# Turning x and the attention weights by VectorE's 32-by-32 block transposes instead of on TensorE

## What was changed

The convolution's tiles are taken in the order x, B, C (before: B, C, x). VectorE transposes each x tile in 32-by-32 blocks, so that sixteen copies must put the blocks in their place: six on ScalarE, ten on GpSimd. The softmax weights are treated likewise in each token tile, with sixteen smaller copies. The value product of a token tile is issued in the next one. TensorE takes z's first tile ahead of B's transpose.

```diff
+        def block_move(i, j):
+            to = x_tok[32 * j:32 * j + 32, :, :].rearrange("p t (f i r) -> p i f t r", f=4, i=4)[:, i]
+            of = zg[32 * i:32 * i + 32, :, :].rearrange("p f (t j r) -> p j f t r", t=NT, j=4)[:, j]
+            return to, of
+        p_blk = turned[:, 0, :].rearrange("p (h k) -> p h k", h=QH)
+        def p_move(i, j):
+            return pT[32 * j:32 * j + 32, :, 32 * i:32 * i + 32], p_blk[32 * i:32 * i + 32, :, 32 * j:32 * j + 32]
+        ACT_MOVES = ((0, 0), (0, 1), (0, 2), (0, 3), (1, 0), (1, 1))
+        POOL_MOVES = tuple((i, j) for i in range(4) for j in range(4) if (i, j) not in ACT_MOVES)
...
 # GpSimd, a group
+                pool.wait_ge(s["blocks_ok"], 4 * (G + 1))
+                for i, j in POOL_MOVES:
+                    to, of = block_move(i, j)
+                    pool.tensor_copy(to, of).then_inc(s["moved_pool"], 1)
...
+                def move_p(t):
+                    T = G * NT + t
+                    pool.wait_ge(s["p_blocks"], T + 1)
+                    pool.wait_ge(s["o_mm"], T)
+                    for i, j in POOL_MOVES:
+                        to, of = p_move(i, j)
+                        pool.tensor_copy(to, of).then_inc(s["p_pool"], 1)
...
                     (xdtd, as before)
+                    move_p(t)
                     (c_dec, as before)
...
 # ScalarE, a group
-                tok(0)
-                tok(1)
-                skip_x(0)
+                for i, j in ACT_MOVES[0:3]:
+                    move_x(i, j)
                 tanh(5)
+                for i, j in ACT_MOVES[3:]:
+                    move_x(i, j)
+                turned_b()
                 gains(0, 0)
                 gains(0, 1)
...
 # ScalarE, a token tile
+                    softmax_exp()
                     if t == 0:
                         tanh_gate(0)
-                        for f in range(2, 5):
-                            tok(f)
-                    softmax_exp()
-                    if t == 0:
                         hi_next(5)
-                        for f in range(1, 4):
-                            skip_x(f)
...
+                    move_p()
+                    if t == 0:
+                        skip_x(3)
+                    if t < NT - 1:
+                        tanh_gate(t + 1)
+                        if t:
+                            values_out(t - 1)
+                        gains(t + 1, 0)
+                        gains(t + 1, 1)
...
 # VectorE
+                def transpose_blocks(f):
+                    dve.wait_ge(s["silu_ok"], G * 6 + f + 1)
+                    dve.transpose(zg[:, f, :], conv[:, f, :]).then_inc(s["blocks_ok"], 1)
...
+                    def transpose_p():
+                        dve.wait_ge(s["p_act"], T)
+                        dve.wait_ge(s["p_pool"], len(POOL_MOVES) * T)
+                        dve.wait_ge(s["p_ok"], T + 1)
+                        dve.transpose(p_blk.rearrange("p h k -> p (h k)"), probs[:, :, :].rearrange("p h k -> p (h k)")).then_inc(s["p_blocks"], 1)
...
                     maximum()
                     if t == 0:
+                        times_dt(t)
                         dve.wait_ge(s["cbm_ok"], G + 1)
                     masked_gains()
-                    if t < 2:
+                    if t == 1:
                         times_dt(t)
                     divide()
+                    transpose_p()
                     if t == 0:
                         gate(0)
                         lo_next(5)
...
 # TensorE
-                tok(0)
-                tok(1)
+                z_tile(0)
+                turn_b()
                 (C B^T)
-                z_tile(0)
...
                 (scores of tile t)
-                    if t == 0:
-                        for f in range(2, 5):
-                            tok(f)
                     if t < NT - 1:
                         z_tile(t + 1)
+                        if t:
+                            weigh_values(G, t - 1)
                         (state product)
-                        turn_p(G, t)
                         if t:
                             from_state(G, t)
                         diagonal(G, t)
-                        weigh_values(G, t)
```

More of the change, by code:

```diff
@@ L171, in hybrid_block @@
             "tab_rep", "tab_mm", "tab_sb", "tab_out", "tab_in", "swap_ok", "cos_ok", "v_raw", "vT_mm", "v_ok",
-            "qkT_mm", "qkT_sb", "conv_mm", "tapped", "conv_ok", "tanhed", "silu_ok", "tok_mm", "tok_sb",
+            "qkT_mm", "qkT_sb", "conv_mm", "tapped", "conv_ok", "tanhed", "silu_ok", "tok_mm", "tok_sb", "blocks_ok", "moved_act", "moved_pool",
             "rows_ok", "rows_out", "sums_in", "grow_in", "fell", "lexp", "grown", "skip_ok", "cb_mm", "cbm_ok", "s_mm", "smx", "sexp", "p_ok", "z_mm", "ztanh", "zg_ok",
-            "m_ok", "pT_mm", "pT_sb", "off_mm", "scaled", "y_mm", "y_done", "xdt_ok", "xdtd_ok", "st_mm", "st_ok", "gated", "squared", "sq_ok",
+            "m_ok", "p_blocks", "p_act", "p_pool", "off_mm", "scaled", "y_mm", "y_done", "xdt_ok", "xdtd_ok", "st_mm", "st_ok", "gated", "squared", "sq_ok",
             "norm_mm", "mean_ok", "means_out", "means_in", "root_ok", "roots_out", "roots_in", "yn_ok", "o_mm", "o_sb",
@@ L203, in tile_done @@
                 eng.wait_ge(s["blk_done"], G * PER_G + (3 + f // 2))
-        TOK_BANK = (2, 1, 3, 7, 6)
         H_TURNED = (1, 3, 4, 5)
@@ L216, in conv_col @@
         def conv_col(G, f):
-            return G + INNER // P if f == 0 else G + (INNER + STATE_W) // P if f == 1 else G * 4 + f - 2
+            return G * 4 + f if f < 4 else G + (INNER if f == 4 else INNER + STATE_W) // P
         def group_heads(G):
@@ L291, in spread_roots @@
                 sp.wait_ge(s["mean_ok"], g + 1)
-                sp.dma_start(mean_scr[g], conv[0:P:32, 4, 0:P]).then_inc(s["means_out"], 16)
+                sp.dma_start(mean_scr[g], conv[0:P:32, 5, 0:P]).then_inc(s["means_out"], 16)
                 sp.wait_ge(s["means_out"], 16 * (g + 1))
@@ L298, in spread_roots @@
                 sp.wait_ge(s["roots_out"], 16 * (g + 1))
-                sp.dma_start(conv[:, 3, :], root_scr[g].rearrange("p t -> (p t)").partition_broadcast(P)).then_inc(s["roots_in"], 16)
+                sp.dma_start(conv[:, 4, :], root_scr[g].rearrange("p t -> (p t)").partition_broadcast(P)).then_inc(s["roots_in"], 16)
             v = raw[0][:, 0:4 * QKV0].rearrange("p (k n) -> p k n", k=4)
@@ L315, in _ @@
                 n = PER_G * g
-                v = raw[(n + 2) % 2].rearrange("p (k n) -> p k n", k=KD)
-                put(n + 2, [(v[:, :, 0:P], rows_of(w_in, 0, KD, C_B + g * P, P)),
-                            (v[:, :, P:2 * P], rows_of(w_in, 0, KD, C_C + g * P, P))])
[L319 to L324, removed]
+                for r in range(2):
+                    put(n + 2 + r, [(wide((n + 2 + r) % 2), rows_of(w_in, 0, KD, C_X + g * XW + 256 * r, 256))])
+                if g:
+                    spread_sums(g, 0)
+                    sp.wait_ge(s["off_mm"], g * (NT - 1))
+                    sp.dma_start(tables, tab_scr).then_inc(s["tab_in"], 16)
+                v = wide((n + 4) % 2)
+                put(n + 4, [(v[:, :, 0:P], rows_of(w_in, 0, KD, C_B + g * P, P)),
+                            (v[:, :, P:2 * P], rows_of(w_in, 0, KD, C_C + g * P, P))])
                 if g == 0:
@@ L464, in group @@
                     root_y(G - 1)
-                view = lambda b: b[:, :].rearrange("p (h d) -> p h d", h=SH)
+                pool.wait_ge(s["blocks_ok"], 4 * (G + 1))
+                pool.wait_ge(s["tab_out"], 16)
+                for i, j in POOL_MOVES:
+                    to, of = block_move(i, j)
+                    pool.tensor_copy(to, of).then_inc(s["moved_pool"], 1)
+                view = lambda b: b[:, :].rearrange("p (h d) -> p h d", h=SH)
+                def move_p(t):
[5 more added lines that the diff above has]
+                        pool.tensor_copy(to, of).then_inc(s["p_pool"], 1)
                 for t in range(NT - 1):
@@ L473, in group @@
                                        ALU.mult).then_inc(s["xdtd_ok"], 1)
+                    pool.wait_ge(s["xdtd_ok"], G * (NT - 1) + t + 1)
+                    move_p(t)
+                    pool.wait_ge(s["p_pool"], len(POOL_MOVES) * (T + 1))
                     pool.wait_ge(s["grow_in"], 16 * (G * (NT - 1) + t + 1))
-                    pool.wait_ge(s["silu_ok"], G * 6 + 2)
+                    pool.wait_ge(s["silu_ok"], G * 6 + 6)
                     if t:
@@ L484, in group @@
                     pool.tensor_tensor(c_dec[:, :, :], grow_bc[:, :, :],
-                                       conv[:, 1, (t + 1) * P:(t + 2) * P].unsqueeze(1).to_broadcast([P, SH, P]),
+                                       conv[:, 5, (t + 1) * P:(t + 2) * P].unsqueeze(1).to_broadcast([P, SH, P]),
                                        ALU.mult).then_inc(s["grown"], 1)
+                pool.wait_ge(s["grown"], (G + 1) * (NT - 1))
+                move_p(NT - 1)
```

(118 more changed lines are left out.)

## The program it belongs to

```python
u = rmsnorm(h, mix_pre_norm)
q, k, v, z, xbc, dt_raw, g_a, g_b = split(u @ w_in)
xbc = silu(causal_dwconv(xbc))            # x | B | C
probs = softmax([q k^T / 8, sink])        # window of two 64-token chunks
out = probs @ v                           # sums over keys: probs must have keys on partitions
xdt = x * dt                              # tokens on partitions; the conv left features there
y = (C B^T * decay) @ xdt + C @ state + x * d_skip
state = decay * state + B^T (xdt * decay_to_end)
y = rmsnorm_group(y * silu(z))
h = h + rmsnorm((sig(g_a) * (out @ w_attn_out) + sig(g_b) * (y @ w_ssd_out)) @ w_out)
h = h + rmsnorm(ffn(rmsnorm(h)))
```

## Baseline

| | before |
|---|---|
| time, median of 3 | 1024.55 us (1024.27 to 1024.71) |
| profiled execution's own time | 1024.24 us |
| its span in the trace | 1022.2 us |
| TensorE matmul busy | 1013.4 us, 99% |
| VectorE busy | 626.8 us, 61% |
| ScalarE busy | 474.3 us, 46% |
| GpSimd busy | 87.3 us, 9% |
| VectorE, 70 to 390 us (the groups' part) | 260.35 of 320 us |
| chain that ended last | TensorE 95% of the span |

### Profiler output for the unedited kernel

How to read it: one execution, slowest core, us unless ns; L and a number is a source line. 1 busy time by engine, 2 the same in 40 slices (tenths; PEclk the granted TensorE clock), 3 DMA queues, 4 the chain that set the end, 5 groups by cost and what they waited for, 6 DMA issues and landing times.

```text
span 1022.2 us, 13492 instructions
## 1 busy us (share of the span) xinstructions
PE 1013.4 (99%) x5191; PEld 842.9 (82%) x5191; DVE 626.8 (61%) x837; ACT 474.3 (46%) x817; POOL 87.3 (9%) x132
## 2 busy tenths in 40 slices
PE   9999999999999999999999999999999999999997
PEld 8888788878888888888888888898888888888886
DVE  6778897888779789443222243776666666732114
ACT  6667756764766577332221232644344344331121
POOL 7003000300120030000000030300000000000001
PEclk9999999999999999999999999999999999999999
DMA  7443541535244332332323425332233233232312
GB/s 210 135 134 113 170 116 54 154 124 144 93 151 110 122 124 83 109 108 88 118 83 122 151 97 167 80 83 82 82 100 105 82 109 97 83 123 83 124 42 83
DMA packets 119226, 113.36 MB, mean 111 GB/s; under 512 B 13999, under 2 KB 108811, under 8 KB 119179
## 3 DMA queue, kind: packets, MB, share of 16 engines
q1 hardware_dynamic: 119179, 112.72, 35.8%
HBM read 109.94 MB, written 2.77 MB: 110 GB/s over the span
## 4 chain that ended last, share of the span: by engine, by line
PE 95%; ACT 1%; DMA 1%; DVE 1%; SPq 1%; issue 0%; POOL 0%; DVEq 0%; POOLq 0%; ACTq 0%
PE ps L1449 22%; PE ps L1451 22%; PE ps L1450 22%; PE ps L1457 5%; PE ps L1458 5%; PE ps L1456 5%; PE ps L1577 3%; PE ps L1646 2%; PE ps L1780 2%; PE ps L1647 2%; PE ps L1648 2%; PE ps L1793 1%; PE ps L1741 1%; PE ps L1613 1%; PE ps L1594 1%; DMA raw<-in_w_up_dram 1%
## 5 line engine op out<-in xcount | busy, mean ns | idle before, releaser
L958 DVE TENSOR_TENSOR wlo<-raw,whi 128x2048 fp32r<-128x2048 f32 (+2 forms) x82 | 184.0, 2244 | 199.4 <-ACT whi L522 199.3
L1449 PE MATMUL ps<-uhi,whi 128*128 128x512 f32 x768 | 301.7, 393 | 0.0
L1451 PE MATMUL ps<-uhi,wlo 128*128 128x512 f32 x768 | 299.1, 389 | 0.0
L1450 PE MATMUL ps<-ulo,whi 128*128 128x512 f32 x768 | 298.9, 389 | 0.0
L522 ACT ACTIVATE whi<-raw 128x2048 fp32r<-128x2048 f32 (+2 forms) x82 | 154.0, 1879 | 167.1 <-PE ps L1458 93.0
L1451 PEld LDWEIGHTS ps<-uhi,wlo 128*128 128x128 f32 x768 | 144.2, 188 | 30.2
L1449 PEld LDWEIGHTS ps<-uhi,whi 128*128 128x128 f32 x768 | 144.2, 188 | 30.1 <-issue 0.8
L1450 PEld LDWEIGHTS ps<-ulo,whi 128*128 128x128 f32 x768 | 144.3, 188 | 29.1
L1378 DVE SCALAR_TENSOR_TENSOR yT<-ps,fpar,yT 128x511 f32<-128x511 f32 x88 | 65.8, 749 | 36.5 <-ACT yT L915 34.9
L915 ACT ACTIVATE yT<-ps,fpar 128x512 f32<-128x512 f32 x44 | 34.1, 780 | 97.8 <-DVE fpar L1373 68.0
L1449 PE MATMUL ps<-rhi,whi 128*128 128x512 f32 x192 | 74.8, 390 | 0.0
(11 more groups left out here) (268 smaller groups left out, 1367.6 us busy)
## 6 DMA issues: line engine op xcount, KB each, us to landing
raw<-in_w_in_dram SPq DMA_DIRECT2D x24, 1024.0 KB
raw<-in_w_up_dram SPq DMA_DIRECT2D x44, 512.0 KB
raw<-in_w_down_dram SPq DMA_DIRECT2D x11, 1024.0 KB
sums_bc<-sum_rows_scratch SPq DMA_DIRECT2D x16, 512.0 KB, 3.8
raw<-in_w_ssd_out_dram SPq DMA_DIRECT2D x8, 1024.0 KB
raw<-in_w_in_dram SPq DMA_DIRECT2D x15, 512.0 KB
grow_bc<-sum_rows_scratch SPq DMA_DIRECT2D x12, 512.0 KB, 5.1
raw<-in_w_attn_out_dram SPq DMA_DIRECT2D x4, 1024.0 KB
```

Of the source, the lines that this page charges most:

```text
L958: dve.tensor_tensor(wlo[sl][:, 0:width] if into is None else into, raw[sl][:, 0:width], h.bitcast(F32), ALU.subtract).then_inc(s["lo_done" ...
L1449: pe.matmul(bank(b)[:, span], hi_[:, k, c], ah[:, span], start=first and k == ks[0], stop=False)
L1450: pe.matmul(bank(b)[:, span], hi_[:, k, c], al[:, span], start=False, stop=False)
L1451: ins = pe.matmul(bank(b)[:, span], lo_[:, k, c], ah[:, span], start=False, stop=last and k == ks[-1])
```

## Measured

The edit cost 3.0% of the run time.

The changed kernel took 1055.78 us (median of 6 runs, 1053.69 to 1057.06) beside 1024.26 us for the kernel before: a ratio of 1.0305, interval 1.0292 to 1.0318. It is 31 us slower. The profiled execution's span grew from 1022.2 to 1052.2 us.

What follows compares the result with a forecast made beforehand. The prediction took TensorE to bound the groups. From 1024.5 us it took off 15.5 us for transposes leaving TensorE and added 10 us for waits, giving 1019 us, range 1007 to 1031.

Steps and rivals of the forecast that it cites:

- TensorE bounds the groups: In the groups, TensorE is busy 99% of the span, so work leaving its queue shortens the time unless another engine arrives late.
- 15.5 us leave TensorE: From TensorE's queue, 64 x transposes give 7 us and 64 weight transposes 8.5 us, 15.5 us in all.
- A wait of about 1 us for the weight split, and as much for the state product of tile 1: TensorE waits about 1 us at each of these two places, as TensorE arrives earlier and xdt is later on VectorE.
- It hurts in the first two token tiles: Tighter timing costs about 3 us per group, mainly in the first two token tiles, 12 us or somewhat less in all.
- GpSimd's copies take 0.3 us each, and ten of them with c_dec, GpSimd's product of C with the decays, fit a token tile: On GpSimd, ten copies take 3 us, which with c_dec's 2.4 us fits a token tile of about 9.6 us.
- The strongest way to a slower kernel: GpSimd copies take 0.6 us or slow VectorE, holding TensorE 16 us in all: about 1035 us; chance of slower 0.28.

## Review

### Why the prediction was wrong

The main cause of the 31 us is the weights' half of the change, in which VectorE turns the softmax weights in blocks and sixteen copies per token tile, ten on GpSimd and six on ScalarE, put the blocks in place. With it undone and only x turned by VectorE the kernel took 1018.35 us (ratio 0.9933, 0.9917 to 0.9950), against 1055.78 us with both. Within it, GpSimd's ten copies are the larger part and ScalarE's order the smaller, and they hide each other: ten copies made into two (without the move of blocks between partitions) gave 1036.83 us, the tanh of the gate moved ahead of ScalarE's copies 1048.99 us, both together 1020.17 us, which is still not below x alone. Between the last and the changed kernel lie 34.4 us of span: 24.6 us are TensorE's idle time, 9.8 us its busy time for the same 5063 matmuls, at a mean granted clock of 0.991 instead of 0.999.

- *TensorE bounds the groups.* True before, with 8.8 us idle in 1022.2. It no longer held after: TensorE idled 38.8 us, and the chain that ended last lay only 75% on it.
- *15.5 us leave TensorE.* Too large. With x alone its busy time fell by 6.2 us (7 forecast); with both halves and the waits mostly out of the way by 9.8 us. So the weights' half was worth 3.6 us, not 8.5. At the one place compared, beside the state product, four transposes cost 0.34 us, not the 0.53 us read from the starts of two sets of matmuls: without them the next set starts 1.05 us after the state product, where the transposes had started after 0.86 us.
- *A wait of about 1 us for the weight split, and as much for the state product of tile 1.* The first was 0.86 us. The second was 2.10 us, and not only because VectorE has one transpose more ahead of xdt: its maximum for the softmax had been held.
- *It hurts in the first two token tiles.* Only in part. From the scores of tile 0 to those of tile 1 the changed kernel is 2.2 us faster per group, from tile 1 to tile 2 it is 3.2 us slower (4.8 in the third group), and from tile 3 to the next group 4.8 to 6.5 us slower.
- *GpSimd's copies take 0.3 us each, and ten of them with c_dec, GpSimd's product of C with the decays, fit a token tile.* This is the step that failed, though not by the price of a copy: 123 of the 160 took under 0.3 us. Twelve were held beside VectorE's weight split and took 1.67 to 2.24 us, so ten took 3.9 to 6.2 us, and the value product waited for the last of them 6.1 us in all. Fitting the period was the wrong question: behind the copies c_dec, and with it what VectorE does beside c_dec, came to lie elsewhere. In the kernel before, VectorE's maximum met the end of c_dec in two token tiles of four and took 0.76 us there, 0.16 us in the others. In the changed kernel it met the start of c_dec in tile 1 and took 2.25 us, and in tile 3 it took 1.81 to 2.18 us. Over the kernel that instruction grew from 7.4 to 20.3 us.
- *Not in the prediction at all:* ScalarE's six copies (1.91 us) stand ahead of the tanh that VectorE needs before it can scale the state and take the next maximum. VectorE waited for that tanh 14.9 us, against 2.4 us before.
- *The strongest way to a slower kernel* named GpSimd's queue, and copies that take longer or slow VectorE: the right place, with 1035 us for it and a 28% chance of a slower kernel. Its size was 2 us more in two tiles of each group; TensorE's idle time came to 3.0 us in tile 1 and 4.6 to 4.8 us from tile 3 on. It left out ScalarE's order and the clock: right behind a wait of 2.10 us the granted clock was 0.50, which is 1.2 GHz, and sixteen matmuls took 1.97 us instead of 1.09. Four such stretches made up 16.2 us, which by an estimate cost about 8 us, half their length.

On the hold, the Trainium skill (GPSIMD Engine Reference, Specifications) says that GpSimd shares its SBUF interfaces with VectorE and contends with VectorE's instructions that have two SBUF inputs or run in a mode with two ports. The trace agrees in that a two-input instruction that took 0.16 us elsewhere took 2.25 us beside c_dec. An instruction with one input, a tensor_scalar on four numbers, took 2.38 us beside it as well when the tanh was moved; in which mode it ran no run shows.

What stays open: of the loss through GpSimd, the share of VectorE's hold beside GpSimd's instructions and that of GpSimd's late delivery of the copies and of c_dec. Replacing c_dec by two one-input copies, with the tanh moved, gave 1041.61 us instead of 1048.99, but VectorE was then held beside those copies and xdtd, so it does not decide.

### What to carry to other kernels

Work taken from the bounding engine lands in other queues, and what counts there is not whether it fits the period but what stands behind it in that queue and what it then runs beside. The price of an instruction by itself, right here for the copies, says little where its neighbours on another engine can hold it. When several engines form a loop per tile, follow that loop once with the new instructions in place, and put what the next engine waits for (here the tanh) ahead of what is needed only a tile later (here the copies). The two causes hid each other, so a fix of one alone showed a fraction of its worth; try them together before one is ruled out.

### What the runs showed of the hardware

A VectorE instruction can be held until a GpSimd instruction beside it ends: 0.16 us became 2.25 us beside a two-input product of 2.41 us. It goes the other way too: beside VectorE's weight split, which has two inputs, a GpSimd copy of 32x128 took 2.23 us instead of 0.29, and one of 128x256 that takes 0.40 us alone took 2.39 us, as this timeline of the kernel with both edits shows.

```profile
266.59 2.27 DVE L1009 TENSOR_TENSOR wlo<-raw,whi 128x2048 fp32r<-128x2048 f32 x1
266.73 2.39 POOL L492 COPY pT<-qk_rot 128x256 f32<-128x256 f32 x1
...
277.09 0.40 POOL L492 COPY pT<-qk_rot 128x256 f32<-128x256 f32 x1
```

VectorE's transpose of 128x512 in 32-by-32 blocks took 0.71 us, near the other passes of that size (0.65 to 0.69 us where nothing held them).

TensorE's granted clock fell to 0.50 in four stretches of the changed kernel's groups, each during or soon after a wait of 1.8 to 2.8 us; other waits of that length were not followed by it. In the kernel with both edits, where no wait in the groups was longer than 0.8 us, it stayed at 1.00 there.
